# Modulation tiles in pairs: 24 key and value products between two pairs instead of 12 between two single tiles

**Profiler page.** The page is one execution under the profiler, slowest core; times in us unless marked ns, Lnnn a source line. Parts: engine busy times, 40 slices in busy tenths (PEclk is TensorE's granted clock), DMA queues, the critical chain, the costliest instruction groups (busy, mean ns, idle before and its releaser), DMA issues.

```text
span 2107.8 us, 30928 instructions
## 1 busy us (share of the span) xinstructions
PE 2045.4 (97%) x12240; PEld 1773.7 (84%) x12240; DVE 1349.2 (64%) x1785; ACT 1045.2 (50%) x1434; POOL 66.4 (3%) x67
## 2 busy tenths in 40 slices
PE   6999999999999998999999999999899999999998
PEld 3667888788899888999998888888799889997886
DVE  3448855467766656666776666666775756775554
ACT  4223455544444444444466666666555445774332
POOL 0001200000000000000001000000000000000000
PEclk9999999999999999999999999999999999999998
DMA  8774532357765553454454455555454454334552
GB/s 344 302 325 161 200 119 100 120 220 266 290 243 180 216 199 119 157 187 178 173 201 176 167 191 199 185 179 200 145 187 172 149 199 161 119 119 160 209 190 80
DMA packets 57801, 394.58 MB, mean 187 GB/s; under 512 B 6624, under 2 KB 9104, under 8 KB 10592
## 3 DMA queue, kind: packets, MB, share of 16 engines
q1 hardware_dynamic: 54240, 376.07, 49.0%
q0 software_dynamic: 2448, 15.51, 1.9%
q10 hardware_dynamic: 1008, 1.53, 0.2%
HBM read 390.92 MB, written 2.16 MB: 186 GB/s over the span
## 4 chain that ended last, share of the span: by engine, by line
PE 90%; DVE 5%; ACT 2%; issue 1%; DMA 1%; DVEq 0%; ACTq 0%; SPq 0%
PE ps L2131 12%; PE ps L2133 12%; PE ps L2132 12%; PE ps L2151 10%; PE ps L2143 9%; PE ps L2145 9%; PE ps L2144 9%; PE ps L2152 5%; DVE w_lo L1133 2%; PE ps L2233 1%; PE ps L2377 1%; PE ps L2355 1%; PE ps L2218 1%; DMA raw<-in_tiles 1%; PE ps L2565 1%
## 5 line engine op out<-in xcount | busy, mean ns | idle before, releaser
L1133 DVE TENSOR_TENSOR w_lo<-raw,w_hi 128x1024 fp32r<-128x1024 f32 (+1 forms) x612 | 747.0, 1234 | 493.4 <-ACT w_hi L487 491.9
L487 ACT ACTIVATE w_hi<-raw 128x1024 fp32r<-128x1024 f32 (+1 forms) x612 | 637.0, 1051 | 601.2 <-PE ps L2133 289.7
L2143 PE MATMUL ps<-act,w_hi 128*128 128x256 f32 x1152 | 333.3, 289 | 2.0 <-DVE w_lo L1133 1.2
L2144 PE MATMUL ps<-act,w_hi 128*128 128x256 f32 x1152 | 326.9, 284 | 0.0
L2145 PE MATMUL ps<-act,w_lo 128*128 128x256 f32 x1152 | 326.8, 284 | 0.0
L2151 PE MATMUL ps<-act,w_hi 128*128 128x512 f32 x896 | 315.2, 397 | 1.3 <-DVE side L1406 1.3
L2131 PE MATMUL ps<-w_hi,act 128*128 128x512 f32 (+1 forms) x640 | 256.4, 401 | 6.2 <-DVE act L1176 2.8
L2152 PE MATMUL ps<-act,w_lo 128*128 128x256 f32 x896 | 250.2, 279 | 0.0
L2133 PE MATMUL ps<-w_hi,act 128*128 128x512 f32 (+1 forms) x640 | 249.1, 389 | 0.0
L2132 PE MATMUL ps<-w_lo,act 128*128 128x512 f32 (+1 forms) x640 | 248.5, 388 | 0.0
L2131 PE MATMUL ps<-w_hi,gated 128*128 128x512 f32 x576 | 227.5, 395 | 2.6 <-DVE gated L1946 1.4
(11 more groups left out here) (314 smaller groups left out, 2726.5 us busy)
## 6 DMA issues: line engine op xcount, KB each, us to landing
raw<-in_tiles SPq DMA_DIRECT2D x350, 1024.0 KB, 4.8
gatedf<-acs_dram POOLq DMA_DIRECT2D x8, 1024.0 KB, 7.7
raw<-in_tiles SPq DMA_DIRECT2D x4, 672.0 KB, 4.5
x<-in_x SPq DMA_DIRECT2D x2, 1024.0 KB, 6.4
side<-in_ctx SPq DMA_DIRECT2D x2, 1024.0 KB, 10.9
side<-in_ln_g POOLq DMA_DIRECT2D x2, 1024.0 KB, 6.6
side<-in_ln_b POOLq DMA_DIRECT2D x2, 1024.0 KB, 10.6
out_dram<-x SPq DMA_DIRECT2D x8, 256.0 KB, 2.5
```

The lines of the kernel that those rows point to most:

```text
L487: e.activation(w_hi[:, nth(u) % SPLIT, :, :w], raw[:, t % RAW, 2 * h:2 * h + 2, :w], ACT.Copy).then_inc(hi_done, 1)
L1133: e.tensor_tensor(w_lo[:, slot, :, :w], raw[:, t % RAW, 2 * h:2 * h + 2, :w], w_hi[:, slot, :, :w].bitcast(F32), ALU.subtract).then_inc(lo ...
L2143: e.matmul(o, wh, hi, start=first and f % 2 == 0, stop=False, skip_group_check=True)
L2144: e.matmul(o, wh, lo, start=False, stop=False, skip_group_check=True)
```

**Old kernel.**

| what | value |
|---|---|
| median of three runs | 2109.41 us (2108.68 to 2111.22) |
| profiled execution | 2109.44 us |
| its span in the trace | 2107.8 us |
| mean granted clock of TensorE | 0.987 of full speed |
| TensorE busy | 2045.4 us, 97% of the span |
| VectorE busy | 1349.2 us, 64% |
| ScalarE busy | 1045.2 us, 50% |
| HBM traffic | 186 GB/s on average over the span |

**Computes.**

```python
shift, scale, gate = jnp.split(silu_c @ w_ada[l] + b_ada[l], 3, axis=-1)
shift_c, scale_c, gate_c = jnp.split(silu_cc @ w_ada[l] + b_ada[l], 3, axis=-1)
h = _modulate(_rmsnorm(xs, norm_g[l]), shift[:, None], scale[:, None])     # h * (1 + scale) + shift
hc = _modulate(_rmsnorm(cs, norm_g[l]), shift_c, scale_c)
pc_kv = hc @ w_l[:, OFF_K:OFF_ZA]          # keys and values of the 256 context tokens
p = h @ w_l                                # its columns K and V: those of the 256 latent tokens
```

**Modification.** Only the order of calls in TensorE's loop changes; no instruction is added or removed. `modulation(p, 1)` moves to right behind `modulation(p, 0)`, ahead of `value(p-2, 2)` and `value(p-2, 3)`; `modulation(p, 3)` moves to right behind `modulation(p, 2)`, ahead of `keys(p-1, 1)`. So between two pairs of ada tiles there are now 24 product matmuls (for p = 1, where no value of part p-2 exists, 12), and another 24 with `turn_rows(p)` among them before the next pair.

```diff
             turn_rows(0)
             for p in range(1, 8):
                 modulation(p, 0)
+                modulation(p, 1)
                 if p >= 2:
                     value(p - 2, 2)
                     value(p - 2, 3)
-                modulation(p, 1)
                 keys(p - 1, 0)
                 modulation(p, 2)
+                modulation(p, 3)
                 keys(p - 1, 1)
-                modulation(p, 3)
                 value(p - 1, 0)
                 turn_rows(p)
                 value(p - 1, 1)
```

**Forecast.** The prediction took the stage as bound by TensorE, loads a short way behind. From 2109.4 us: joins -4.4, late loads +19.2, old wait -0.8, table loads +1.0, clock +11 gave 2135.4, stated as 2135, range 2122 to 2142.

**After the run.** Run time went up by 1.2%.

The changed kernel took 2134.91 us (median of 4 runs, 2133.99 to 2137.49), the kernel before 2109.05 us beside it. The ratio is 1.0125, with a 95% interval of 1.0113 to 1.0138: slower by 26 us. The forecast was 2135. The profiled execution is the slowest of the four (2137.49 us, span 2135.7); its span is 27.9 us longer than that of the kernel before.

The account below looks back on a forecast made before the run.

Parts of the forecast that it names:

- Late load: At tile (p,3) in turns 2 to 7, the load lands late and TensorE waits 3.2 us each: 19.2 us lost.
- Turn 5: At tile (5,3), beside the table loads: 1.0 us extra loss, bounds 0 and 1.8; 0.8 us of old waiting is absorbed.
- Joins: On TensorE, a second ada tile directly behind another costs 0.86 instead of 1.20 us: 13 x 0.34 = 4.4 us gained.
- Clock: At the six waits, 2.9 us idle brings half-clock spells on TensorE, 1.8 us each: +11 us.
- The rival that the clock stays up: At the six waits of TensorE, no half-clock spells, only waiting: 2124.4 us; chance 0.15.
- No second late tile: At tile (p+1,1), behind (p,3) in the load queue: 1.0 us of slack, so no second wait.
- Not late: At VectorE's split of the values, kv(p-1) is released 3.2 us earlier, only joins remain: 2104.2 us; chance 0.07.
- Dearer: In turns' waits, longer half-clock spells (6 x 3.05 us) or a second late tile a turn: 2142.7 us; chance 0.06.
- cancelled: At tile (p,3), waits of about 0.7 us each cancel the joins: 2109 us, no change; chance 0.02.

Follow-up runs that it names:

- Experiment 5: Kernel before, TensorE's order untouched, with six VectorE memsets (2.9 us) ahead of the split of the values' half of kv(1) to kv(6): 2128.83 us, ratio 1.0091.
- 6: Changed kernel with both halves of kv(p) split directly behind each other, ahead of affine, h_low and value sums (not p = 7): 2108.99 us, ratio 0.9999.
- experiment 10: Changed kernel with only the table loads parted (256 KB as before, the rest with part 7): 2131.53 us, ratio 1.0106 to the kernel before.
- experiment 8: Changed kernel with both splits of kv(p) early and the table loads parted: 2105.32 us, ratio 0.9982 to the kernel before.
- 12: Kernel before with four ada tiles in one piece, both splits early, value sums last, turn_rows(p) later, table loads parted: 2101.52 us, ratio 0.9964.
- the filled kernel: Changed kernel with unread matmuls between ada tiles 2 and 3 of turns 2 to 7, filling TensorE's idle time: 2126.27 us, ratio 1.0084.
- experiment 1: Kernel before with only ada tiles 0 and 1 of a turn joined, tile 3 left behind keys(p-1,1): 2119.21 us, ratio 1.0047.
- experiment 2: Kernel before with only ada tiles 2 and 3 of a turn joined: 2124.02 us, ratio 1.0069.
- experiment 3: Changed kernel with VectorE's split of the values' half of kv(p) moved ahead of the two value sums: 2121.67 us, ratio 1.0060.

**Why the prediction was right.**

*Late load.* Six waits of 3.2 us at (p,3), of which TensorE would show 2.9 us as idle; measured 2.94 to 3.02 in four of them, 3.13 and 4.41. The chain was the one given: last product of value(p-2,3), value sum, split, 4.8 us of DMA. Experiment 5 makes the same loss by the release alone, 6 takes the loss away by the release alone. Turn 5 was under-sized: 1.4 us on top instead of 1.0, and by experiment 10 (3.06 us left of 4.41) that is what the table loads add. Tile (1,3), for which no wait was forecast, waited 0.59 us: in this run its load was issued at 38.36, 1.1 us later than before, while TensorE asked for it as early as reckoned.

*Joins.* Forecast 4.4 us for thirteen, 0.34 each. In the changed kernel they are only what the balance leaves over, 4.2 us for twelve. Where the pairs are whole they show directly: 0.30 us a join in experiment 8, and up to 0.37 in 12.

*Clock.* Forecast six spells at 1.8 us, 11 in sum; measured six, which cost 11.5 us if half of the busy time in them is lost, 10.7 us turn by turn against the filled kernel, and 8.6 us by the medians. The rival that the clock stays up is refuted: at idle times of 2.94 to 4.41 us it fell six times of six. Had the Trainium skill's rule on gaps (TensorE: Matmul & The Clock Gate, section "Why this matters for your kernels") kept the clock up here, the time would have been near 2124. These six idle times lie about at the length that the Trainium skill names and above it, so they say little against its rule; experiment 5, with half clock at five idle times of 1.97 to 2.10 us, does not agree with it.

*No second late tile.* Right for the changed kernel: tile (3,1) was issued at 59.37 and took 10.3 us, there at 69.7 and wanted at 72.35. That is 2.7 us of slack instead of the 1.0 forecast, as the half clock makes the turn longer; in experiment 1 the slack is gone.

*Rivals.* "Not late" (2104) is what the kernel becomes when the release is moved and the tables are parted: 2105.3 in experiment 8. "Dearer" and "cancelled" didn't occur. The mechanism is the one forecast; that the total fits to 0.1 us is luck. Counted as the prediction counts it, from tile (p,2) to (p,3) less the 0.86 us that a tile needs before its neighbour can start, the waits are 20.0 us instead of 19.4, net of the one before; with 10.7 us for the clock the twelve joins would be -4.5 us instead of -4.1, and with 11.5 even more. And the profiled run is 2.6 us above the median, with 1.8 us of its span outside the stretch.

**What to carry to other kernels.**

When uses are moved together in a ring of slots, list for each use when its slot was released and by whom, and count the work left between that release and the use: here 7.8 us became 3.5 against 6.7 needed, for a gain of 0.3 us a join. Check the uses behind the late one too, since their loads queue behind it. If the release is what is late, move the release first; then the same bunching can pay (3 us here, once the table loads were out of the way too). Idle times of 2 to 3 us on TensorE can cost about half as much again by the clock that falls at them: here 20 us of waiting and 11 of clock.

**What was not expected of the hardware.**

Idle time and the clock do not go together by length alone. In experiment 5 waits of about 2.0 us had half clock behind them five times of six; in experiment 2 five waits of 1.67 to 2.10 us had none; in experiment 3 one of 2.69 us had none and one of 2.09 us did. What decides besides the length, no run here shows. A single 1 MB load with nothing queued ahead of it took 4.7 to 4.9 us in most turns, but 6.2 to 6.6 beside the table loads (turn 5) and now and then 5.1 to 5.9 away from them (turns 2 and 6 of experiment 3, turn 6 of the kernel before). The kernel before, with 1.15 us of slack at tile (p,3), waited there only in turn 5; a schedule without slack pays each time.
